# Where the sample group's attention is woven into the feed-forward products of a hybrid decoder layer on eight cores

## The diff under test

The steps of the sample group's attention come in another order and at other points. The queries of a head are padded right after the transposes of the head before, no longer just ahead of its first key product; the transposes `sT` come ahead of the first output projection `sW` of the head before. The early steps of head 0 stand in the second output product `O(1)` instead of the first. The down products of a group have a point after every second feature chunk instead of every fourth; a point earns credit for loads by 1.1 instead of 1.25 (0.95 instead of 1.15 for the catching up). A point also ends at `sR` and after the first `sW` of a head.

```diff
--- before.py
+++ after.py
@@ -122,18 +122,19 @@
 
 
 def sample_steps():
+    yield ('sQ', 0)
     for h in range(4):
-        yield ('sQ', h)
         yield ('sK', h, 0)
         if h:
             yield ('sP', h - 1)
         for n in range(1, 4):
             yield ('sK', h, n)
         yield ('sX', h)
+        yield ('sT', h)
+        if h < 3:
+            yield ('sQ', h + 1)
         if h:
             yield ('sW', h - 1, 0)
-        yield ('sT', h)
-        if h:
             yield ('sW', h - 1, 1)
         for n in range(4):
             yield ('sV', h, n)
@@ -170,7 +171,7 @@
     mine = list(sample_steps())
     again = list(again_steps())
     loads = ('sK', 'sV', 'sW', 'ag', 'ad')
-    stop = ('sX', 'sT', 'sP', 'sO', 'sN', 'a0')
+    stop = ('sX', 'sT', 'sP', 'sO', 'sN', 'sR', 'a0')
 
     def one(steps):
         while steps:
@@ -196,26 +197,25 @@
         if p == 0:
             for fb in range(KC):
                 yield ('O', p, fb)
-                if fb % 4 == 3:
-                    yield from one(mine)
                 if fb == 7:
                     yield ('ovO', p)
         else:
-            yield from one(mine)
-            yield from one(mine)
+            yield mine.pop(0)
             yield ('ovO', p)
             for fb in range(KC):
                 yield ('O', p, fb)
+                if fb in (2, 5, 8, 11, 13):
+                    yield from one(mine)
     credit = [0.0]
 
     def point(worth):
         steps = mine or again
-        credit[0] += worth * (1.25 if mine else 1.15)
+        credit[0] += worth * (1.1 if mine else 0.95)
         while steps and (credit[0] >= 1 or steps[0][0] not in loads):
             ev = steps.pop(0)
             yield ev
             credit[0] -= ev[0] in loads
-            if ev[0] in stop:
+            if ev[0] in stop or ev[0] == 'sW' and ev[2] == 0:
                 break
 
     yield ('fgu', 0)
@@ -230,14 +230,14 @@
         if gi + 2 < len(FG):
             for dm in range(KC):
                 yield ('d', gi, dm)
-                if dm % 4 == 3:
+                if dm % 2 == 1:
                     yield from point((f1 - f0) / 8)
     for fc in range(FG[-1][0] + 1, FC):
         yield ('fgu', fc)
         yield from point(1)
     for dm in range(KC):
         yield ('d', len(FG) - 2, dm)
-        if dm % 4 == 3:
+        if dm % 2 == 1:
             yield from point(1)
     yield from again
```

## The program it belongs to

```python
def cross_attn(hn, mk, mv, w_q, w_o):
    b, t, _ = hn.shape
    q = (hn @ w_q).reshape(b, t, X_HEADS, X_HD)
    s = jnp.einsum('bthd,bmhd->bhtm', q, mk).astype(jnp.float32) * (X_HD ** -0.5)
    p = jax.nn.softmax(s, axis=-1).astype(mv.dtype)
    o = jnp.einsum('bhtm,bmhd->bthd', p, mv).reshape(b, t, D_MODEL)
    return o @ w_o


def conv_ffn(hn, prev, w_g, w_u, c_w, c_b, w_d):
    gc, new_prev = causal_conv(hn @ w_g, prev, c_w)
    return (jax.nn.silu(gc + c_b) * (hn @ w_u)) @ w_d, new_prev
```

## Where the time went without the edit

| what | value |
|---|---|
| time, median of 3 runs | 1993.22 us (1991.58 to 1995.29) |
| the profiled execution, its own time | 1989.16 us |
| its span, slowest core | 1988.1 us |
| spans of the eight cores | 1974.3 to 1988.1 us |
| TensorE (PE) busy | 1881.2 us, 95% |
| VectorE (DVE) busy | 895.0 us, 45% |
| ScalarE (ACT) busy | 510.1 us, 26% |
| GpSimd (POOL) busy | 348.9 us, 18% |
| queue of the slabs, share of the 16 DMA engines | 67.9% |
| share of the chain that ended last | PE 82%, DMA 7%, DVE 5%, issue 3%, ACT 2% |
| mean granted clock of the eight cores | 0.985 to 0.988 |

### Its profile

The page is one execution under the profiler, slowest core; times in us unless marked ns, Lnnn a source line. Parts: engine busy times, 40 slices in busy tenths (PEclk is TensorE's granted clock), DMA queues, the critical chain, the costliest instruction groups (busy, mean ns, idle before and its releaser), DMA issues.

```text
span 1988.1 us, 35562 instructions; the slowest of 8 cores (1974.3 to 1988.1 us)
## 1 busy us (share of the span) xinstructions
PE 1881.2 (95%) x14272; PEld 1218.4 (61%) x14272; DVE 895.0 (45%) x1417; ACT 510.1 (26%) x809; POOL 348.9 (18%) x385
## 2 busy tenths in 40 slices
PE   4889999999999999999999999999899999999995
PEld 2556766677666664544666666666566666666654
DVE  4654335555533334437353333333345344544347
ACT  5653322233203332136112100220122012111043
POOL 1130000211210010000212211221122112222047
PEclk9999999999999999999999999999999999999998
DMA  9666478998879489893698889889688787978425
GB/s 260 145 130 109 94 157 211 199 161 147 151 124 246 66 138 159 141 170 64 111 165 141 148 151 156 142 155 154 123 149 151 134 155 132 163 135 156 79 39 181
DMA packets 59762, 287.89 MB, mean 145 GB/s; under 512 B 6432, under 2 KB 13136, under 8 KB 37456
## 3 DMA queue, kind: packets, MB, share of 16 engines
q0 software_dynamic: 37536, 224.90, 67.9%
q1 hardware_dynamic: 19760, 56.51, 8.6%
q10 hardware_dynamic: 2304, 4.20, 0.6%
HBM read 487.52 MB, written 22.96 MB: 257 GB/s over the span
## 4 chain that ended last, share of the span: by engine, by line
PE 82%; DMA 7%; DVE 5%; issue 3%; ACT 2%; POOL 1%; DVEq 0%; SPq 0%; ACTq 0%; POOLq 0%
PE pa L575 44%; PE pb L575 31%; PE pc L575 3%; PE pd L575 3%; DMA s_ws<-w_fgu 2%; DMA s_stg<-x_all 2%; DMA s_ws<-w_fd 1%; DMA s_ws<-w_conv 1%; DMA s_ws<-cache_mem_k 1%; DVE s_RH L1711 1%; DVE s_RH L1717 1%; DVE s_t L1717 1%; DMA s_ws<-w_k 0%; DVE s_ub L1711 0%; DVE s_acc L1711 0%
## 5 line engine op out<-in xcount | busy, mean ns | idle before, releaser
L575 PE MATMUL pa<-s_RA,s_ws 128*128 128x364 bf16 (+3 forms) x4000 | 611.2, 310 | 18.8 <-DMA s_ws<-w_fgu 6.0
L575 PEld LDWEIGHTS pa<-s_RA,s_ws 128*128 128x128 bf16 x4000 | 371.4, 97 | 231.1 <-issue 30.7
L575 PE MATMUL pb<-s_RA,s_ws 128*128 128x364 bf16 (+3 forms) x2320 | 357.4, 311 | 3.9 <-DMA s_ws<-w_k 3.9
L575 PEld LDWEIGHTS pb<-s_RA,s_ws 128*128 128x128 bf16 x2320 | 221.8, 97 | 126.2 <-issue 6.4
L575 PE MATMUL pa<-s_RB,s_ws 128*128 128x364 bf16 (+4 forms) x1440 | 231.3, 315 | 7.1 <-DMA s_ws<-w_fd 4.3
L575 PE MATMUL pb<-s_RB,s_ws 128*128 128x364 bf16 (+4 forms) x1440 | 229.9, 314 | 1.8 <-POOL s_RB L2368 1.5
L575 PEld LDWEIGHTS pa<-s_RB,s_ws 128*128 128x128 bf16 x1440 | 139.0, 97 | 88.3 <-issue 10.2
L575 PEld LDWEIGHTS pb<-s_RB,s_ws 128*128 128x128 bf16 x1440 | 139.4, 97 | 81.5 <-issue 3.4
L1711 DVE TENSOR_TENSOR s_gs<-pa,s_rstdf 128x686 f32<-128x686 f32 (+1 forms) x65 | 57.0, 904 | 277.6 <-PE pa L575 277.6
L1717 DVE SCALAR_TENSOR_TENSOR s_cc<-s_gs,s_cf,s_cc 128x1026 f32<-128x1026 f32 (+3 forms) x176 | 137.4, 820 | 70.3 <-ACT s_cc L1626 67.5
L1711 DVE TENSOR_TENSOR s_RH<-pa,s_RH 128x342 f32<-128x342 f32 (+5 forms) x113 | 94.7, 855 | 135.4 <-PE pa L575 135.3
(11 more groups left out here) (387 smaller groups left out, 1886.2 us busy)
## 6 DMA issues: line engine op xcount, KB each, us to landing
s_ws<-w_fgu POOLq DMA_DIRECT2D x65, 1024.0 KB, 11.5
s_ws<-w_fd POOLq DMA_DIRECT2D x32, 1024.0 KB, 10.6
s_ws<-w_xo POOLq DMA_DIRECT2D x16, 1024.0 KB, 16.8
s_ws<-cache_mem_k POOLq DMA_DIRECT2D x16, 1024.0 KB, 11.7
s_ws<-cache_mem_v POOLq DMA_DIRECT2D x16, 1024.0 KB, 12.9
s_ws<-w_conv POOLq DMA_DIRECT2D x24, 512.0 KB, 8.0
s_RH<-x_all SPq DMA_DIRECT2D x16, 546.0 KB, 24.1
s_s0b<-state_gla SPq DMA_DIRECT2D x16, 512.0 KB, 7.9
```

The source lines that it names most:

```text
L575: return pe.matmul(out, lhsT=lhsT, rhs=rhs, start=first, stop=last, skip_group_check=True)
```

## A guess before measuring

The prediction took TensorE to set the time where the change acts, losing only short waits between products. Its sum was 1993.2 - 12 - 2.5 + 4 = about 1983 us, between 1973 and 1993.

## Measured

Change in run time: +1.8%.

The changed kernel took 2026.93 us (2023.76 to 2043.37) against 1992.4 us for the kernel before: a ratio of 1.0182, with a 95% interval of 1.0133 to 1.0230. It is slower by 1.8%. Some executions of such a kernel run slower on one die at a lower granted clock, and every ratio in this text leaves these out. The profiled execution took 2024.0 us; its slowest core, core 4, had a span of 2022.9 us and a mean granted clock of 0.977. In the profile before, core 4 had a span of 1978.8 us, and the slowest was core 1 with 1988.1 us.

What follows compares the result with a forecast made beforehand.

Steps and rivals of the forecast that it cites:

- The waits of the order: In the sample steps: waits for VectorE, `nsum` and padded queries, with a slow first product, go; together 12 us less.
- the transposes' wait: In the sample attention: three waits for VectorE to clear the output projection's bank, 4.2 us, go with a point between.
- that for `nsum`: At block 21: the matrix of ones waits 4.1 us; goes, as the sample attention's end falls into the third down group.
- those for padded queries: In the sample attention: waits of 2.3 us go, since sQ now stands well ahead of sK.
- a slow first product at block 21: After the gap at block 21: 8.98 us against 7.56 us for the same 48 matmuls; the 1.4 us more goes.
- The crowded stretch before the second output product: Before the second output product: moving the first four key products and slabs out relieves it, 2 to 3 us less.
- Waits for slabs, 4 us more: In the down groups, 9 sample slabs beside 4 own: waits for DMA, 10.3 us before, grow by some 4 us.
- The price of 13 slabs: In a down group: a 1024 KB slab takes 6.2 us at 170 GB/s, so 13 need 80 us.
- TensorE's work in such a group: In a down group with 13 slabs: TensorE's work estimated at 74 us, against 80 us of transfers.
- The lead of the ring: In the down groups: three slabs of lead, about 18 us, should cover most of what transfers lack.
- The other side that I named: In four down groups: transfers fall behind, each waits 4 to 5 us, clock lowered, about 1999 us; slower had 0.13.

## Afterwards

### Why the prediction was wrong

I forecast 1983 us, a gain of 10 us; the kernel took 2026.93 us, 34.5 us more than before. The main cause of the measured outcome is that the changed kernel hands out the sample group's slabs in the down groups faster than the DMA engines bring them: 9 in the group of blocks 4 to 11, beside its own 4, against 5 before. TensorE then waits for slabs, 38.7 us on the mean core from 930 to 1840 us, against 5.1 us. Three runs show it. (A point is a place between the big products where sample steps are handed out; credit is what the points have earned so far towards slabs.) With as many points and the same order, but each point of a down product worth half as many slabs and the old rate of credit, the kernel took 1997.0 us in place of 2024.0 us, and the mean wait was 23.5 us. With half the bytes in each slab of keys and values, and all points and the order left as changed, it took 1995.5 us, and the mean wait was 22.8 us. The new points alone in the kernel before cost 1.06% (0.65 to 1.47%).

- **The waits of the order, 12 us less: right for the waits, not for the clock.** I forecast that the transposes' wait (4.2 us), that for `nsum` (4.1 us) and those for padded queries (2.3 us) go; all went, with 0.4 us left. On core 4 all waits other than for slabs fell by 7.6 us up to 1840 us. The 1.4 us of a slow first product at block 21 did not come back: that product now waits 2.93 us for VectorE's convolution and takes 9.24 us.
- **The crowded stretch before the second output product, 2.5 us less for taking four slabs of keys out of it: right in size, its reason not shown.** From the first matmul with the sums of squares at the start of the attention stage to the second block's gate product the mean core took 219.2 us before and 216.9 us after, 2.3 us less (core 4 218.7 and 217.4 us). But from 850 to 900 us the DMA engines are as full after the change (1.01 to 1.02) as before, so that the transfers were relieved is not shown.
- **Waits for slabs, 4 us more: this is the step that failed.** The term measured +38.8 us on core 4 in waits, and some 10 us more in slower products. The price of 13 slabs, 80 us, was right: the group of blocks 4 to 11 took 80.1 us with the DMA engines at 1.00. Its other side was not: I put TensorE's work in such a group at 74 us. A chunk takes 3.5 us in the trace, 16 of them 56 us, and nine sample steps of 0.55 to 0.93 us bring it to 61 to 64 us. So the shortfall was some 17 us in that group, not 6 us, and its four waits, 5.32, 5.19, 1.57 and 2.99 us, make 15.1 us of it.
- **The lead of the ring, put at 18 us and meant to cover most of the shortfall: it is not there when it is needed.** This belongs to the same step, and by it even 17 us would have been covered. I counted on three slabs that lie ready. A point that uses two or three slabs at once takes the lead away in 2 us. With the new order and the old points, whose down groups hand out no more slabs than before, the kernel still took 2023.1 us, for it has four points of three slabs with a wait of 7.1 to 8.6 us behind each (core 4). I had looked at slabs per group and not at slabs per point.
- **The other side that I named**, transfers behind in four groups with 4 to 5 us of waits in each, a lowered clock and 1999 us, is what happened in kind. Core 4 waited 31.2 us in or behind the four groups, where 16 to 20 us were named, and 12.1 us elsewhere up to 1840 us, where none were. I gave "slower" 0.13. By slabs per group it should have had more than half.

My second theory, that the density was all, fell as well. The new order with its stops is a second cause: a point that ends at the transposes hands out nothing now, the next one ends after one output projection, the credit stays, and a later point pays it out in three slabs. With the new order and stops but the old points and rate the kernel took 2023.1 us; holding each point of that kernel to two slabs took it only to 2012.2 us, since the third slab went to the next point. In the changed kernel the same bound made no difference that can be told (1.0169 against 1.0182), so there the two causes overlap and don't add: the density alone gives 29.1 us of waits, the order alone 37.1 us, both together 38.7 us. How the 34.5 us divide between them stays open.

The gain of the order is real but small beside this. In the kernel with the new order and each point of a down product worth half as many slabs, 12.7 us of waits other than for slabs went from 930 to 1840 us on the mean core and 18.4 us of waits for slabs came, and from the second block's gate product to the end the mean core took 1053.2 us against 1046.9 us.

The clock is part of the bill. In the changed kernel 48 matmuls took 8.84 us behind a wait of 2.99 us, from 1238.7 us on, and 7.16 us at 937.1 us. The granted clock was 0.82 from 1238.7 to 1248.0 us and 1.00 from 937.1 to 944.3 us, so part of the slower product ran at the lower of the two levels, 1.2 GHz instead of 2.4 GHz. The Trainium skill (TensorE: Matmul & The Clock Gate, "HAM oscillation — how this bites in real kernels") describes the same thing, a wait for a transfer between groups of products that makes the next group start at half rate. The trace agrees, with the 0.82 and the 8.84 us.

For the rate of the slabs the Trainium skill (HBM Reference, "Specifications (TRN2)") gives an effective 358 GB/s or so for a core, its share when both cores of a pair are streaming. A slab lands as 1024 KB of bf16 but is read as twice as many bytes of f32. From 850 to 900 us the kernel before moved 170 GB/s with its DMA engines full, which is 340 GB/s read, an estimate worked out from that row; the trace is close to the page's figure.

### What to carry to other kernels

Before steps that need transfers are moved between stages, divide both sides by time at every stage: slabs times the time of one, against the products' own time read from the rows, not against a round figure. A ring of a few places covers a burst only as long as one point uses fewer slabs than there are places behind the one in use. A pacing rule with credit should lose what it can't spend, or spread it, and a point that hands out nothing should not be paid back at once; a bound of two slabs a point was not enough here (2023.1 to 2012.2 us). Waits for data that are put in cost their length and the slower products behind them: here 38.8 us of waits and some 10 us of longer products on core 4.

### What the runs showed of the hardware that was not expected

- A sample key product of 16 matmuls, each with 32 columns of weights and 256 columns of data, took 0.62 us on the timeline, and 8 value products of 512 columns 0.61 us, though a single one of them has a duration of 273 and 379 ns. They write four different quarters of the bank's rows, and I take it that they overlap by that, which no run shows. My 74 us for a group's work come out only at about 2 us for such a step.
- One slab asked for behind landed ones needed 9.75 us from its issue to the first product that used it, against 6.2 us of transfer at 170 GB/s. So this one transfer, which nothing hid, cost half as much again as its bytes.
